# Sums of squares of a trunk kernel's norms, added on GpSimd with one matmul per group

### What does this kernel compute?

```python
def rmsnorm(x, g):
    xf = x.astype(jnp.float32)
    y = xf * lax.rsqrt(jnp.mean(xf * xf, axis=-1, keepdims=True) + EPS)
    return (y * g.astype(jnp.float32)).astype(x.dtype)

def trunk_layer(x, p, conv_buf, pool_buf, start, w):
    h = rmsnorm(x, w['g_ffn1'])
    x = x + 0.5 * swiglu(h, w['w_ffn1_up'], w['w_ffn1_down'])     # D_FF = 2816
    h = rmsnorm(x, w['g_mix'])
    z = h @ w['w_in']
    ...
    merged = g[:, :, 0] * y_a + g[:, :, 1] * y_b + g[:, :, 2] * y_c
    x = x + merged @ w['w_o']
    h = rmsnorm(x, w['g_ffn2'])
    x = x + 0.5 * swiglu(h, w['w_ffn2_up'], w['w_ffn2_down'])
    h = rmsnorm(x, w['g_ple'])
    x = x + jax.nn.sigmoid(h @ w['w_ple_gate']) * (p @ w['w_ple_proj'])
    return x, v_a, new_conv, new_pool
```

### What was edited?

All norms but the first now take the path that the odd ones had, with the adds on GpSimd: the square of chunk 0 goes into an fp32 total (two in cinp, the third in a new tile sum2), the squares of chunks 1 to 7 go into the three xcb buffers, GpSimd adds them to the total, and the last add writes bf16. One matmul per group then sums over the partitions. The sum is scheduled once, after chunk 7, and the lags are longer; in the last group of a half the sum's lag is 2 items.

```diff
--- before.py
+++ after.py
@@ -23,7 +23,7 @@
 HEAD = 4
 TAIL = 3
 
-LAGS = {"down": (0, 1), "wo": (0, 2), "ple": (1, 3)}
+LAGS = {"down": (0, 2), "wo": (0, 5), "ple": (1, 5)}
 
 APPLIES = {"down": 8, "wo": 2, "ple": 2, "up": 4, "u": 8, "xc": 8}
 G_FFN1, G_MIX, G_FFN2, G_PLE, C_SCALE, B_CONV, LN_G, LN_B = 0, 8, 16, 24, 32, 36, 48, 52
...
@@ -234,14 +231,12 @@
                     run_job(*job)
 
         def stat():
-            t, n, d, g = sums.pop(0)[1]
-            while any(entry[1] == (t, n, d, g) for entry in squares):
+            t, n, g = sums.pop(0)[1]
+            while any(entry[1][:2] == (t, n) and entry[1][3] == g for entry in squares):
                 add("sq", *squares.pop(0)[1])
-            if (t, n, g) not in stat_at:
-                ringS.take((6,) if (t, n) == (0, 8) else (6, 7), (t, n, g), ("ln", t, n, g))
-            add("stat", t, n, d, g)
-            if d == 7:
-                scale(t, n, g)
+            ringS.take((6,) if (t, n) == (0, 8) else (6, 7), (t, n, g), ("ln", t, n, g))
+            add("stat", t, n, g)
+            scale(t, n, g)
 
         def scale(t, n, g):
             ringR.take((4 + g,) if (t, n) == (0, 8) else range(4), (t, n, g), ("apply", t, n, g, 7))
...
@@ -265,16 +260,14 @@
 
         def after_x(kind, t, n, d, g):
             sq_lag, sum_lag = LAGS[kind]
-            if kind == "down" and g == len(GROUPS[t]) - 1:
+            if g == len(GROUPS[t]) - 1:
                 sum_lag = 2
-            sums.append((age[0] + sum_lag, (t, n, d, g)))
-            if n % 2 and d == 0:
-                if g < 2:
-                    ringB.take([g], ("sumsq", t, n, g), ("sqadd", t, n, 7, g))
-                else:
-                    ringX.take([0], ("sumsq", t, n, g), ("sqadd", t, n, 7, g))
-            elif n % 2:
-                ringA.take(range(NTA), ("sqf", t, n, d, g), ("sqadd", t, n, d, g))
+            if d == 7:
+                sums.append((age[0] + sum_lag, (t, n, g)))
+            if d == 0:
+                ringC.take([g], ("sumsq", t, n, g), ("sqadd", t, n, 7, g))
+            else:
+                ringX.take(range(3), ("sqf", t, n, d, g), ("sqadd", t, n, d, g))
             if sq_lag:
                 squares.append((age[0] + sq_lag, (t, n, d, g)))
             else:
...
@@ -578,27 +572,21 @@
             o = sq0_at[key][0] * 512
             return R[:, 20:22, :].rearrange("p a t -> p (a t)")[:, o:o + n]
 
-        def square(t, g, d):
-
-            c0, n = GROUPS[t][g]
-            if t:
-                return R[:, d, c0:c0 + n]
-            if g == 0:
-                return R[:, d // 2, (d % 2) * 512:(d % 2) * 512 + 512]
-            rows = (cinp[:, :] if d < 4 else xcs[:, :, :].rearrange("p a t -> p (a t)")).bitcast(BF16)
-            return rows[:, (d % 4) * 512:(d % 4) * 512 + 512]
-
-        def sum_rows(t, nn, g):
-
-            if g < 2:
-                i, freed = tmpB_at["sumsq", t, nn, g]
-                return tmpB[i], freed
-            i, freed = xcb_at["sumsq", t, nn, g]
+        def total(t, nn, g):
+
+            i, freed = total_at["sumsq", t, nn, g]
+            return (sum2 if i == 2 else cinp[:, 512 * i:512 * i + 512]), freed
+
+        def sqf_rows(*key):
+            i, freed = xcb_at[("sqf",) + key]
             return xcb[i], freed
 
-        def sqf_rows(*key):
-            i, freed = tmpA_at[("sqf",) + key]
-            return tmpA[i], freed
+        def sum_bf(t, nn, g):
+
+            c0, n, cs = cols(t, g)
+            if (t, nn) == (0, 8):
+                return R[:, 3, g * 512:g * 512 + 512]
+            return (hT if nn % 4 else R)[:, 7, cs]
 
         def conv_runs(t, l, j, g):
 
@@ -656,18 +644,10 @@
                     b = take("bdsum")
                     e.matmul(b[:, :], ones_bf[0:64, :], bd_b[:, :, :], start=True, stop=True).then_inc(*tick("bdsum"))
                 elif kind == "stat":
-                    t, nn, d, g = k
-                    c0, n, cs = cols(t, g)
-                    if nn % 2:
-                        if d == 7:
-                            w.wait_ge(*done("sqadd", t, nn, d, g))
-                            e.matmul(take_stat(t, nn, g)[:, :n], ones_bf[:], hT[:, 7, cs], start=True, stop=True).then_inc(*tick("stat", t, nn, g))
-                        continue
-                    w.wait_ge(*done("sq", t, nn, d, g))
-                    src = square(t, g, d) if nn == 8 else (R if nn % 4 == 0 else hT)[:, d, cs]
-                    last = e.matmul(take_stat(t, nn, g)[:, :n], ones_bf[:], src, start=(d == 0), stop=(d == 7))
-                    if d == 7:
-                        last.then_inc(*tick("stat", t, nn, g))
+                    t, nn, g = k
+                    n = cols(t, g)[1]
+                    w.wait_ge(*done("sqadd", t, nn, 7, g))
+                    e.matmul(take_stat(t, nn, g)[:, :n], ones_bf[:], sum_bf(t, nn, g), start=True, stop=True).then_inc(*tick("stat", t, nn, g))
                 elif kind == "up":
                     t, l, wh, f, g = k
                     c0, n, cs = cols(t, g)
@@ -785,15 +765,15 @@
                         w.wait_ge(*done("wores", t, nn // 4, d, g))
                     else:
                         w.wait_ge(*done("padd", t, nn // 4 - 1, d, g))
-                    if nn % 2:
-                        buf, freed = sum_rows(t, nn, g) if d == 0 else sqf_rows(t, nn, d, g)
-                        if freed:
-                            w.wait_ge(*done(*freed))
-                        dst = buf[:, :n]
-                    elif nn == 8:
-                        dst = square(t, g, d)
-                    else:
-                        dst = (R if nn % 4 == 0 else hT)[:, d, cs]
+                    buf, freed = sqf_rows(t, nn, d, g) if d else total(t, nn, g)
+                    if freed:
+                        w.wait_ge(*done(*freed))
+                    if d == 0 and nn % 4 == 2 and g == 0:
+                        w.wait_ge(*done("convs", t, nn // 4, 3))
+                        w.wait_ge(*done("ybin", t, nn // 4, 3, len(GROUPS[t]) - 1))
+                    if (t, nn, d, g) == (0, 1, 0, 0):
+                        w.wait_ge(*done("ws_cast"))
+                    dst = buf[:, :n]
                     e.activation(out=dst, in_=xT[:, d, cs], func=AF.Square).then_inc(*tick("sq", *k))
                 elif kind == "rstd":
                     t, nn, g = k
@@ -949,8 +929,8 @@
                             w.wait_ge(*done("stat0", t, len(GROUPS[t]) - 1, 7))
                         elif t == 1 and f >= 4:
                             w.wait_ge(*done("apply", 1, 0, 2, (f - 4) // 2))
-                        elif t == 1:
-                            w.wait_ge(*done("stat", 0, 8, 0))
+                        elif t == 1 and f == 3:
+                            w.wait_ge(*done("stat", 0, 8, 1))
                     b = bank_of("up_u", *k)
                     e.tensor_tensor(out=R[:, f, cs], in0=tmpA[tmpA_at[("silu",) + k][0]][:, :n], in1=b[:, :n], op=ALU.mult).then_inc(*tick("act", *k))
                 elif kind == "down":
@@ -961,16 +941,6 @@
                         w.wait_ge(*done("xre%d" % d, d))
                     e.scalar_tensor_tensor(out=xT[:, d, cs], in0=b[:, :n], scalar=0.5, in1=xT[:, d, cs],
                                            op0=ALU.mult, op1=ALU.add).then_inc(*tick("res", *k))
-                elif kind == "sq" and k[1] % 2:
-                    t, nn, d, g = k
-                    c0, n, cs = cols(t, g)
-                    total = sum_rows(t, nn, g)[0][:, :n]
-                    w.wait_ge(*done("sq", *k))
-                    if d:
-                        if d > 1:
-                            w.wait_ge(*done("sqadd", t, nn, d - 1, g))
-                        e.tensor_tensor(out=hT[:, 7, cs] if d == 7 else total, in0=total, in1=sqf_rows(*k)[0][:, :n],
-                                        op=ALU.add).then_inc(*tick("sqadd", *k))
                 elif kind == "vstats":
                     t, l = k
                     w.wait_ge(*done("consts"))
@@ -990,7 +960,8 @@
                         w.wait_ge(*done("ybin", *taps_before))
                         w.wait_ge(*done("convs", *taps_before[:3]))
                     w.wait_ge(*done("consts"))
-                    w.wait_ge(*done("ws_cast"))
+                    for g in range(len(GROUPS[t])):
+                        w.wait_ge(*done("sqadd", t, 4 * l + 1, 7, g))
                     e.tensor_copy(out=cinp[:, 0:2], in_=hist_c[:, l, j, :]).then_inc(*tick("convh", *k))
                 elif kind == "conv":
                     t, l, j, g = k
@@ -1164,6 +1135,15 @@
                         pt, pl = (t, 0) if l else (t - 1, 1)
                         w.wait_ge(*done("pp", pt, pl, 7, len(GROUPS[pt]) - 1))
                     e.dma_start(out=pT[:, :, 0:c1 - c0], in_=p_d[l, :, :, c0:c1].rearrange("k p t -> p k t")).then_inc(*land("pin", t, l))
+                elif kind == "sq" and k[2]:
+                    t, nn, d, g = k
+                    n = cols(t, g)[1]
```

(14 more changed lines are left out.)

### Where does the old version spend its time?

The page is one execution under the profiler, slowest core; times in us unless marked ns, Lnnn a source line. Parts: engine busy times, 40 slices in busy tenths (PEclk is TensorE's granted clock), DMA queues, the critical chain, the costliest instruction groups (busy, mean ns, idle before and its releaser), DMA issues.

```text
span 3159.8 us, 49134 instructions; the slowest of 8 cores (3153.0 to 3159.8 us)
## 1 busy us (share of the span) xinstructions
PE 3082.6 (98%) x17008; PEld 1672.4 (53%) x17151; DVE 1280.5 (41%) x2350; ACT 926.8 (29%) x1736; POOL 464.6 (15%) x906
## 2 busy tenths in 40 slices
PE   7999999999999999999999999999999999999997
PEld 2444444444444444444566556666656665666664
DVE  2225644226214644214522664522362257553226
ACT  3114323115112523113511342311151135232115
POOL 2111111111111111111111111111111111111110
PEclk9999999999999999999999999999999999999999
DMA  9455456544454545546574443544335434445431
GB/s 176 72 82 73 61 77 91 78 70 74 76 77 75 81 61 87 81 71 116 127 142 73 77 74 61 88 74 68 62 59 86 74 62 73 68 71 85 67 64 57
DMA packets 143116, 252.18 MB, mean 80 GB/s; under 512 B 19104, under 2 KB 33696, under 8 KB 142880
## 3 DMA queue, kind: packets, MB, share of 16 engines
q0 software_dynamic: 125392, 222.68, 46.0%
q1 hardware_dynamic: 17488, 26.35, 2.8%
HBM read 461.50 MB, written 10.10 MB: 149 GB/s over the span
## 4 chain that ended last, share of the span: by engine, by line
PE 91%; DVE 3%; ACT 2%; issue 2%; DMA 1%; DVEq 0%; POOL 0%; ACTq 0%; SPq 0%; POOLq 0%
PE bank L624 89%; DVE sb_hT L941 1%; PE bank L668 1%; DMA sb_xT<-xT 1%; DVE sb_tmpB L1125 1%; ACT L882 0%; DMA sb_unit<-w_ffn_up 0%; DVE sb_xT L941 0%; ACT L803 0%; DVE sb_xT L1127 0%; PE bank L711 0%; ACT sb_rstd L807 0%; PE bank L721 0%; DVE sb_tmpB L1021 0%; DVE sb_tmpB L1016 0%
## 5 line engine op out<-in xcount | busy, mean ns | idle before, releaser
L624 PE MATMUL bank<-sb_hT,sb_unit 128*128 128x512 bf16 (+2 forms) x11110 | 2073.0, 343 | 16.0 <-DVE sb_hT L941 6.4
L624 PEld LDWEIGHTS bank<-sb_hT,sb_unit 128*128 128x128 bf16 x11200 | 1094.7, 98 | 923.1 <-issue 37.5
L624 PE MATMUL bank<-sb_R,sb_unit 128*128 128x512 bf16 (+2 forms) x5078 | 964.1, 341 | 2.2
L624 PEld LDWEIGHTS bank<-sb_R,sb_unit 128*128 128x128 bf16 x5120 | 499.9, 98 | 412.4 <-issue 0.7
L955 DVE TENSOR_TENSOR sb_R<-sb_tmpA,bank 128x512 bf16<-128x512 f32 (+2 forms) x440 | 261.2, 594 | 952.2 <-PE bank L624 910.7
L813 ACT ACTIVATE sb_tmpA<-bank 128x512 f32<-128x512 f32 (+2 forms) x440 | 229.8, 522 | 964.1 <-PE bank L624 949.7
L1159 POOL DMA_DIRECT2D sb_unit<-w_ffn_up x352 | 186.8, 546 | 1023.5 <-PE bank L624 1000.5
L878 ACT ACTIVATE sb_tmpA<-bank 128x512 f32<-128x512 f32 (+2 forms) x240 | 125.3, 522 | 381.1 <-PE bank L624 337.2
L962 DVE SCALAR_TENSOR_TENSOR sb_xT<-bank,sb_xT 128x320 f32<-128x320 f32 (+2 forms) x160 | 95.5, 597 | 295.1 <-PE bank L624 295.1
L941 DVE SCALAR_TENSOR_TENSOR sb_hT<-sb_xT,sb_vec_sb,sb_rstd 128x512 bf16<-128x512 f32 (+2 forms) x296 | 177.6, 657 | 77.8 <-ACT sb_rstd L809 77.8
L797 ACT ACTIVATE sb_tmpA<-sb_xT 128x384 f32<-128x384 f32 (+2 forms) x140 | 77.5, 553 | 439.5 <-DVE sb_xT L962 439.5
(11 more groups left out here) (127 smaller groups left out, 1188.3 us busy)
## 6 DMA issues: line engine op xcount, KB each, us to landing
sb_unit<-w_ffn_up POOLq DMA_DIRECT2D x352, 256.0 KB, 6.2
sb_unit<-w_in POOLq DMA_DIRECT2D x176, 256.0 KB, 6.8
sb_unit<-w_ffn_down POOLq DMA_DIRECT2D x128, 256.0 KB, 5.0
sb_unit<-w_ffn_down POOLq DMA_DIRECT2D x64, 192.0 KB, 4.2
sb_unit<-w_o POOLq DMA_DIRECT2D x32, 256.0 KB, 9.4
sb_unit<-w_ple_gate POOLq DMA_DIRECT2D x32, 256.0 KB, 6.0
sb_R<-xT SPq DMA_DIRECT2D x8, 544.0 KB, 18.0
sb_xT<-xT SPq DMA_DIRECT2D x8, 544.0 KB, 23.1
```

The lines of the kernel that those rows point to most:

```text
L624: last = e.matmul(out, lt, rh, start=(i == 0), stop=(i == len(pairs) - 1))
```

### How long did it take before?

| | before |
|---|---|
| time, median of 3 runs (lowest to highest) | 3487.82 us (3160.44 to 3761.62) |
| the profiled execution's own time | 3161.37 us |
| its span on the slowest core | 3159.8 us |
| PE (TensorE matmul) busy | 3082.6 us, 98% |
| DVE (VectorE) busy | 1280.5 us, 41% |
| ACT (ScalarE) busy | 926.8 us, 29% |
| POOL (GpSimd) busy | 464.6 us, 15%, 906 instructions |
| granted TensorE clock, slowest core | 0.995 |
| chain that ended last | PE 91%, DVE 3%, ACT 2%, issue 2%, DMA 1% |

### What happened to the run time?

The edit cost 1.6% of the run time.

The changed kernel takes 3211.4 to 3213.9 us where the kernel before takes 3160.4 to 3162.3 us: the ratio is 1.0162, 95% interval 1.0132 to 1.0191. It is slower by about 51 us, or 1.6%. (Executions in which the cores of a die showed a lower granted clock, which lifts the medians of most kernels, are left out of the comparisons.)

The account below looks back on a forecast made before the run. TensorE, busy 98% of the span, was taken to set the time. Matmuls 25 plus waits 14, minus later sum 7 and slower last add 2, gave 30 us: from 3161.4 to 3131 us, range 3108 to 3165 us.

Parts of the forecast that it names:

- only has to keep up: GpSimd's 280 added adds: 0.8 to 1.3 us each, less than the 1.5 to 2.4 us between two stat matmuls in ple.
- a way to the other side: GpSimd's adds fall behind in wo, holding square buffers and ScalarE: about 3190 us; chance of over 2% slower 0.03.
- The later sum: First half: about three items left for eight applies of 657 ns; TensorE's 6.4 us wait grows by about 7 us.
- The 14 us of waits: Before the stat matmuls TensorE waits 17.5 us for ScalarE's squares; one matmul, five items later, brings 14 us back.
- the slower last add: At the ends of groups, GpSimd's slower last add costs about 2 us in all.
- The 25 us for the matmuls: In down, wo and ple, 140 of 160 ones-matrix matmuls of the even norms go, saving 25 us of TensorE time.

### Why was the prediction wrong?

The forecast was 3131 us, 30 us faster; measured are 3212 us, 51 us slower, outside its range of 3108 to 3165 us. The time did stay within 2% of before, to which the prediction gave 0.95, but on the other side of it, for reasons that its sum did not have. The account of the 51 us; below the second row each kernel differs from the one above it in one thing:

```
us      kernel
3161.4  before
3152.6  single matmul per group, short lags, one-column adds   -8.8
3171.9  the same with the long lags                           +19.3
3176.6  the same, memsets as long as the adds, reading nothing +4.7
3212.3  the change: GpSimd adds, and so reads                 +35.7
```

**The main cause: a term that the sum did not have.** The prediction took GpSimd as an engine beside VectorE that only has to keep up. It kept up; but VectorE's operations with two inputs in SBUF wait while a GpSimd operation that began earlier reads SBUF. The add to x in ple went from a mean of 599 ns (in the kernel before with longer lags) to 898, the apply (VectorE's scaling of x, which makes the next stage's input) from 657 to 741 ns, and TensorE waits for what they make at the ends of stages. This is shown by two runs: with GpSimd's adds of chunks 1 to 6 replaced by memsets of the same length the kernel took 3176.6 us, and with one-column adds and, behind each, a somewhat shorter multiply that reads SBUF and that no other engine waits for, it took 3206 us, against 3171.9 us without the multiply. The reading is worth 34 to 38 us; GpSimd's adds are held up by VectorE's operations too, and the runs do not part the two directions. The prediction named a way to the other side, GpSimd falling behind and ScalarE held up by its buffers. That was not the mechanism: at 220 of 280 adds GpSimd was idle until the square came, ScalarE waited 1.6 us in all for an add, and GpSimd's time as such costs 5 to 8 us.

**The later sum was undersized.** The prediction gave 7 us for it, as a longer wait for the normalised tiles in the first half. The kernel before with nothing changed but the lags took 3180.2 us, 19 us more, and the lags cost the same 19 us between two versions with one-column adds. The wait that the prediction had in mind grew by 5.5 us with the lags alone (6.4 to 11.9), so that part was sized well. Left out were others: the waits for the last of VectorE's adds behind down grew from 4.0 to 10.2 us, and in ple TensorE waited 5.7 us for ScalarE's sigmoids, which it had not done before, while the waits for squares fell by 7.1 us. By stage, ple lost 9.1 us and the mixer's first items behind down (u and xc) 10.0 us, in both halves. Why these waits grow was not tested apart.

**The 14 us of waits did not come back.** The prediction expected one matmul, five items later, to find its input ready. In the last group of a half the lag is 2, though, and 33 of the 36.1 us in which TensorE waits for GpSimd's last add are there, 10.9 of them at the very end of the kernel, where no product is left. TensorE's waits for squares and sums went from 22.1 to 36.1 us. The prediction had put the slower last add at 2 us.

**The 25 us for the matmuls were counted rightly, and half of them can be seen.** 140 matmuls went, and the wo stages, which hold half of them, became 13.0 us shorter in the changed kernel. The stages of ple did not shorten in this way: with the lags of before and one-column adds, ple is 3.7 us shorter and the first items behind it are 6.0 us longer. In that kernel TensorE waits 22.7 us in 9 waits for the last add of the norms behind ple, where before it waited 17.5 us for their squares, and 5.8 us for ScalarE's sigmoids, where before it did not wait. 14.3 of the 22.7 us stand in ple's last groups, where the lag was 2 items and not the 3 of before. What would bring the rest back was not tried.

**The clock made the waits dearer.** The prediction priced waits at their own length. The changed kernel has 85.3 us at 1.2 GHz instead of 29.6. Of these, 17.0 and 9.1 us lie behind the last product, where the lower level costs TensorE nothing. That leaves 68.3 against 20.5 us; a TensorE that is busy all of such time loses half of it, so up to 24 us of the 51 are lost at the lower level. The fall follows the waits: around 503 to 512 us TensorE was busy for 4.99 of 9 us, and then 26 matmuls took 0.345 us each instead of 0.22. How much of each cause's share is wait and how much is clock was not measured apart.

### What carries over to other kernels?

Before work moves to GpSimd "because it is idle", list VectorE's operations that run at the same time and have both inputs in SBUF: each that comes behind a reading GpSimd operation waits for its end. If those operations stand between two stages of TensorE, the free engine is not free. A place where VectorE's operation has one input in PSUM (586 ns here, 590 before), or a GpSimd operation that only writes, cost nothing of this kind here. And price a wait of TensorE with what the clock does after it, and a lag by the work that is left behind it (here eight applies of 0.7 us), not by the work ahead of it.

### What did the runs show of the hardware?

- VectorE with two SBUF inputs of 384 columns beside a reading GpSimd operation: 1.26 us instead of 0.56, its end 0.42 us behind GpSimd's, where GpSimd's add had begun first. With one input in PSUM (0.54 us) or beside a memset (0.56 us) nothing is lost. The Trainium skill, page "SBUF — State Buffer", section "Who interferes with whom", says that a GpSimd instruction that only writes does not contend with such an operation; by that, the run with the memsets agrees (a mean of 635 ns over ple's adds, 635 with one-column adds).
- GpSimd's adds are held up too: one of 512 columns, 1.27 us alone, took 1.46 us where it began while a pair of applies (506.38 to 507.78 us) was still running, and those of 384 and 512 columns range from 987 to 1822 ns. This is read from the trace; no run isolates it:

```profile
507.44 1.46 POOL L1146 TENSOR_TENSOR sb_cinp<-sb_cinp,sb_xcb 128x512 f32<-128x512 f32 x1 [1.62 <-ACT sb_xcb L777]
```
